# Expert rows multiplied by a gathered gate row and added into the residual in DRAM, in a one-layer inference step

### What does this kernel compute?

```python
h2 = rmsnorm(x, g_moe) * (1.0 + scale2) + shift2      # x: (1152, 1024) rows, 1024 of a prompt and 8 x 16 samples
x = x + gate2 * hier_moe(h2, w_rg, b_rg, w_re, b_re, w1, w3, w2)   # gate2: one row for the prompt, one per sample group
...
# hier_moe: each row goes to 2 of 16 experts
for e in range(N_EXPERTS):
    act = jax.nn.silu(tok @ w1[e]) * (tok @ w3[e])
    out = out + combine[:, e:e + 1] * (act @ w2[e])
...
y = rmsnorm(x, g_final)
```

### What does the change do?

The rows that leave the experts are multiplied by their gate2 row at once, and are added into x1 in DRAM, so that the last stage finds the finished sum. For this the tail works out, per slot, which gate row belongs to it (`grow`), and the nine gate rows stand in DRAM as `grow_d`. GpSimd gathers 128 gate rows per tile into `gr`. VectorE takes both halves of the result, each with a product in place of a copy; ScalarE takes none. `x1_d` gets 128 spare rows for empty slots, which are set to zero in an earlier stage in place of the whole of `moe_d`. The last stage loads one tensor, squares, takes the root and scales.

```diff
-    x1_d = scratch("x1_d", (T, D))
+    x1_d = scratch("x1_d", (T + P, D))
-    moe_d = scratch("moe_d", (T + P, D))
+    grow_d = scratch("grow_d", (NB + 1, D))
...
-                        if 2 <= k < 2 + (TT + 1) // 2:
-                            for t in (2 * k - 4, 2 * k - 3):
-                                sp.dma_start(moe_d[t * P:(t + 1) * P, :], blank[:]).then_inc(blank_out, 16)
+                            sp.dma_start(x1_d[T:T + P, :], blank[:]).then_inc(blank_out, 16)
...
-                    sp.dma_start(ada_d[5], gate_row).then_inc(gate_out, 16)
+                    sp.dma_start(grow_d, gate_row).then_inc(gate_out, 16)
...
+                    do(dve.scalar_tensor_tensor(te2[:], col(0, 1), float(P), te[:], ALU.mult, ALU.add))
+                    do(dve.tensor_scalar(te[:], te2[:], float(SEQ), None, ALU.is_ge))
+                    for b in range(1, NB):
+                        do(dve.scalar_tensor_tensor(te[:], te2[:], float(SEQ + b * NQ), te[:], ALU.is_ge, ALU.add))
+                    do(dve.tensor_copy(grow, te[:]))
...
+                    def gather_gate(n):
+                        if n >= 2:
+                            pool.wait_ge(y_gated, 2 * n - 2)
+                        pool.indirect_dma_start(gr[n % 2][:], None, grow_d, bass.IndirectOffsetOnAxis(ap=grow[:, n:n + 1], axis=0))\
+                            .then_inc(gr_in[n % 2], 16)
+
                     def add_rows(n):
-                        pool.wait_ge(y_act, n + 1)
-                        pool.wait_ge(y_dve, n + 1)
+                        pool.wait_ge(y_gated, 2 * n + 2)
                         if n:
                             pool.wait_ge(y_out, 16 * n)
-                        pool.indirect_dma_start(moe_d, bass.IndirectOffsetOnAxis(ap=dest[:, n:n + 1], axis=0), yo[n % 2][:], None,
+                        pool.indirect_dma_start(x1_d, bass.IndirectOffsetOnAxis(ap=dest[:, n:n + 1], axis=0), yo[n % 2][:], None,
                                                 compute_op=ALU.add).then_inc(y_out, 16)
...
                         if n >= 2:
                             add_rows(n - 2)
+                            if n < NT:
+                                gather_gate(n)
...
-                    def take(n):
-                        act.wait_ge(down_done, 2 * n + 1)
-                        if n >= 2:
-                            act.wait_ge(y_out, 16 * (n - 1))
-                        act.activation(yo[n % 2][:, 0:512], G[:, 4, :], ACT.Copy).then_inc(y_act, 1)
...
                     def take(n):
-                        dve.wait_ge(down_done, 2 * n + 2)
+                        dve.wait_ge(gr_in[n % 2], 16 * (n // 2 + 1))
                         if n >= 2:
                             dve.wait_ge(y_out, 16 * (n - 1))
-                        dve.tensor_copy(yo[n % 2][:, 512:1024], G[:, 5, :]).then_inc(y_dve, 1)
+                        for c in range(2):
+                            dve.wait_ge(down_done, 2 * n + 1 + c)
+                            dve.tensor_tensor(yo[n % 2][:, c * 512:(c + 1) * 512], G[:, 4 + c, :], gr[n % 2][:, c * 512:(c + 1) * 512],
+                                              ALU.mult).then_inc(y_gated, 1)
...
                     for t in range(TT):
-                        sp.dma_start(y[t][:], moe_d[t * P:(t + 1) * P, :]).then_inc(y_in[t], 16)
-                        if t >= EARLY:
-                            sp.dma_start(x1[t][:], x1_d[t * P:(t + 1) * P, :]).then_inc(x1_in[t], 16)
+                        sp.dma_start(x2[t][:], x1_d[t * P:(t + 1) * P, :]).then_inc(x2_in[t], 16)
...
-                        dve.tensor_tensor(y[t][:], y[t][:], g2[t // (TT - 1)][:], ALU.mult).then_inc(gated, 1)
...
-                        dve.tensor_tensor(x1[t][:], x1[t][:], y[t][:], ALU.add).then_inc(x2_ready, 1)
```

More of the change, by code:

```diff
@@ L29 @@
 MASKED = -1.0e30
-EARLY = 1
 LO = 32
@@ L1040, in _ @@
                     sp.wait_ge(last_out, 16)
-                    sp.wait_ge(blank_out, 16 * (TT + 1))
+                    sp.wait_ge(blank_out, 16)
                 @block.tensor
@@ L1392, in __init__, with load @@
             def __init__(self):
-                self.x1 = [sb(f"x1_{j}", [P, D]) for j in range(EARLY)]
-                self.g2 = [sb(f"g2_{j}", [P, D]) for j in range(2)]
                 self.gf = sb("gf", [P, D])
[L1396 to L1408, removed]
+                self.gf_in = sem("last_gf_in")
+            def load(self, sp):
+                sp.dma_start(self.gf[:], g_final.rearrange("(a n) -> a n", a=1).to_broadcast([P, D])).then_inc(self.gf_in, 16)
         class First:
@@ L1440, in load_down, with stage_tail @@
                   .then_inc(self.d_in[n % 2], 16)
-        def stage_tail(mhi, mlo, gate_w, gate_b, gate_row, raw, tile_expert, tile_side, token, dest, share, whi, wlo, staged, first):
+        def stage_tail(mhi, mlo, gate_w, gate_b, gate_row, raw, tile_expert, tile_side, token, dest, share, grow, whi, wlo, staged, first):
             ctx = ExitStack()
@@ L1871, in _, with stage_experts @@
                     do(dve.tensor_tensor(share, col(1, 0), share, ALU.add))
-        def stage_experts(tile_expert, tile_side, tok, dest, share, first, last):
+                    do(dve.scalar_tensor_tensor(te2[:], col(0, 1), float(P), te[:], ALU.mult, ALU.add))
[3 more added lines that the diff above has]
+                    do(dve.tensor_copy(grow, te[:]))
+        def stage_experts(tile_expert, tile_side, tok, dest, share, grow, first, last):
             ctx = ExitStack()
@@ L1890, in stage_experts @@
                 yo = [sb(f"yo{j}", [P, D]) for j in range(2)]
+                gr = [sb(f"gr{j}", [P, D]) for j in range(2)]
+                gr_in = [sem(f"gr_in{j}") for j in range(2)]
                 hg_in = first.hg_in
@@ L1895, in stage_experts @@
                 names = ("g_turned", "g_hi", "g_lo", "u_hi", "u_lo", "d_hi", "d_lo", "up_done", "sg_ready", "gated", "a_ready",
-                         "a_turned", "a_hi", "a_lo", "down_done", "y_act", "y_dve")
+                         "a_turned", "a_hi", "a_lo", "down_done", "y_gated")
                 (g_turned, g_hi, g_lo, u_hi, u_lo, d_hi, d_lo, up_done, sg_ready, gated, a_ready,
-                 a_turned, a_hi, a_lo, down_done, y_act, y_dve) = [sem("e_" + n) for n in names]
+                 a_turned, a_hi, a_lo, down_done, y_gated) = [sem("e_" + n) for n in names]
                 block = ctx.enter_context(nc.Block())
@@ L1938, in _ @@
                             load_up(n + 3, 1)
-                        if n >= 16:
-                            last.load(sp, n - 16)
+                        if n == 16:
+                            last.load(sp)
                 @block.gpsimd
@@ L1958, in _ @@
                     gather(3)
+                    gather_gate(0)
+                    gather_gate(1)
                     for n in range(NT + 2):
@@ L2002, in mm_down @@
                         if n:
-                            pe.wait_ge(y_act, n)
-                            pe.wait_ge(y_dve, n)
+                            pe.wait_ge(y_gated, 2 * n)
                         for c in range(2):
@@ L2069, in _ @@
                             high_act(n - 1)
-                        if n >= 2:
-                            take(n - 2)
                         if n + 1 < NT:
@@ L2143, in stage_final @@
                 sb, sem = holder(ctx, "final")
-                y = [sb(f"y{t}", [P, D]) for t in range(TT)]
-                x1 = last.x1 + [sb(f"x1{t}", [P, D]) for t in range(EARLY, TT)]
-                g2, gf, g2_in, gf_in = last.g2, last.gf, last.g2_in, last.gf_in
+                x2 = [sb(f"x2{t}", [P, D]) for t in range(TT)]
+                gf, gf_in = last.gf, last.gf_in
                 sqd = sb("sqd", [P, D])
                 ss = sb("ss", [P, TT])
[L2149 to L2152, removed]
+                x2_in = [sem(f"x2_in{t}") for t in range(TT)]
+                squared, rooted, inverted, o_ready, o_out = sem("squared"), sem("rooted"), sem("inverted"), sem("o_ready"), sem("o_out")
                 block = ctx.enter_context(nc.Block())
@@ L2163, in _ @@
                         dst = y_prompt[0, t * P:(t + 1) * P, :] if t < TT - 1 else y_sample.rearrange("b i n -> (b i) n")
-                        sp.dma_start(dst, x1[t][:]).then_inc(o_out, 16)
+                        sp.dma_start(dst, x2[t][:]).then_inc(o_out, 16)
                     sp.wait_ge(o_out, 16 * TT)
@@ L2169, in _ @@
                     for t in range(TT):
-                        act.wait_ge(x2_ready, t + 1)
-                        act.activation(sqd[:], x1[t][:], ACT.Square, accum_out=ss[:, t:t + 1]).then_inc(squared, 1)
+                        act.wait_ge(x2_in[t], 16)
+                        act.activation(sqd[:], x2[t][:], ACT.Square, accum_out=ss[:, t:t + 1]).then_inc(squared, 1)
                         act.wait_ge(squared, t + 1)
@@ L2176, in _ @@
                 def _(dve):
[L2177 to L2180, removed]
```

(15 more changed lines are left out.)

### What does the profiler show before the change?

One profiled execution on the slowest core, in us unless ns is written; L12 is line 12 of the kernel. 1 busy time (PEld: TensorE's weight loads), 2 busy tenths in 40 slices (PEclk: granted clock), 3 DMA queues, 4 the chain that ended last, 5 costly groups with the idle time before them and its releaser, 6 DMA issues. The chain is left out here.

```text
span 1648.9 us, 23288 instructions
## 1 busy us (share of the span) xinstructions
PE 1492.5 (91%) x8603; PEld 1314.3 (80%) x8603; DVE 927.8 (56%) x1181; ACT 747.6 (45%) x1074; POOL 170.8 (10%) x126
## 2 busy tenths in 40 slices
PE   5899999999999989888999999889986998999940
PEld 3589899999999988777899999868845876888830
DVE  7622112223333238888766735542256998999948
ACT  8622111223333236777666621221115776777723
POOL 0000000000000010000000002211101423333320
PEclk9999999999999999999999999989987999999975
DMA  8266444458666648666678334354356899999438
GB/s 296 88 159 189 121 145 141 153 156 238 208 201 195 179 136 218 145 157 153 151 176 190 83 105 151 115 192 140 111 187 216 252 334 284 274 286 274 96 55 327
DMA packets 231898, 300.03 MB, mean 182 GB/s; under 512 B 86333, under 2 KB 171429, under 8 KB 231778
## 3 DMA queue, kind: packets, MB, share of 16 engines
q1 hardware_dynamic: 222282, 263.94, 53.4%
q0 software_dynamic: 9504, 34.61, 8.8%
HBM read 264.16 MB, written 87.81 MB: 213 GB/s over the span
## 5 line engine op out<-in xcount | busy, mean ns | idle before, releaser
L751 PE MATMUL G<-hhi,proj_whi 128*128 128x384 f32 x768 | 177.8, 339 | 0.0
L751 PE MATMUL G<-hhi,proj_wlo 128*128 128x384 f32 x768 | 175.5, 336 | 0.0
L751 PE MATMUL G<-hlo,proj_whi 128*128 128x384 f32 x768 | 175.5, 336 | 0.0
L2088 DVE TENSOR_TENSOR experts_ulo<-plain,experts_uhi 128x2048 fp32r<-128x2048 f32 (+1 forms) x68 | 151.3, 2227 | 20.7 <-ACT experts_uhi L2031 19.0
L1110 PE MATMUL G<-items_WT,items_vt 128*128 128x128 f32 x1152 | 151.6, 277 | 1.3 <-DMA items_vc<-in_cache_sb_v_dram 1.3
L1110 PEld LDWEIGHTS G<-items_WT,items_vt 128*128 128x128 f32 x1152 | 142.3, 192 | 2.1 <-DMA items_vc<-in_cache_sb_v_dram 1.5
L751 PEld LDWEIGHTS G<-hhi,proj_whi 128*128 128x128 f32 x768 | 135.8, 188 | 2.3 <-DVE proj_wlo L831 1.9
L751 PEld LDWEIGHTS G<-hhi,proj_wlo 128*128 128x128 f32 x768 | 137.5, 188 | 0.0
L751 PEld LDWEIGHTS G<-hlo,proj_whi 128*128 128x128 f32 x768 | 137.5, 187 | 0.0
L2031 ACT ACTIVATE experts_uhi<-plain 128x2048 fp32r (+1 forms) x68 | 126.5, 1864 | 21.4 <-PEq L80 11.5
L1987 PE MATMUL G<-experts_uhi,experts_ghi 128*128 128x512 f32 x264 | 109.3, 414 | 8.9 <-DVE experts_glo L2093 7.6
(11 more groups left out here) (334 smaller groups left out, 2999.9 us busy)
## 6 DMA issues: line engine op xcount, KB each, us to landing
plain<-in_w_dram SPq DMA_DIRECT2D x132, 512.0 KB
plain<-in_w_dram SPq DMA_DIRECT2D x33, 1024.0 KB
proj_wraw<-in_w_ada_dram SPq DMA_DIRECT2D x24, 512.0 KB
proj_wraw<-in_w_in_dram SPq DMA_DIRECT2D x20, 512.0 KB
qkhi_d<-proj_ohi SPq DMA_DIRECT2D x16, 576.0 KB, 2.8
qklo_d<-proj_olo SPq DMA_DIRECT2D x16, 576.0 KB, 3.0
gate_d<-proj_full SPq DMA_DIRECT2D x15, 576.0 KB, 2.9
pre_raw<-in_w_ada_dram SPq DMA_DIRECT2D x16, 512.0 KB, 5.8
```

Source lines behind the costliest of these rows:

```text
L751: m = pe.matmul(G[:, g + c, 0:CH], w[r][:, k, :], a[:, k, c * CH:(c + 1) * CH], start=k == 0 and q == 0, stop=k == KD - 1 and q == 2)
L2088: dve.tensor_tensor(half(ulo[j], c)[:, part, :], raw_up(side[n], c)[:, part, :], half(uhi[j], c)[:, part, :].bitcast(F32), ALU.subtract).t ...
```

### What were the times without the change?

| what | value |
|---|---|
| median of 3 runs | 1650.41 us (1649.69 to 1652.77) |
| profiled execution, its own time | 1650.67 us |
| span of its profile | 1648.9 us |
| TensorE busy | 1492.5 us (91%) |
| VectorE busy | 927.8 us (56%) |
| ScalarE busy | 747.6 us (45%) |
| GpSimd busy | 170.8 us (10%) |
| DMA, mean | 182 GB/s |
| first VectorE split of the expert stage | at 1247.4 us |
| first load of the last stage is issued | at 1605.9 us |

### Faster or slower?

About level: a run takes 0.44% more time than it did.

The changed kernel took 1658.15 us (median of 5 runs, 1657.09 to 1660.41), 1.0044 times the time before (95% interval 1.0032 to 1.0056): 0.44% slower, 7.7 us. The profiled execution took 1657.09 us with a span of 1655.4 us, 6.5 us over the span before.

The account below looks back on a forecast made before the run. The prediction took VectorE, full beside TensorE, to bound the expert stage, with DMA bounding one patch. Its sum was 1650.4 + 20 (half) + 4 (gathers) + 1 (tail) - 18 (last stage) = 1657 us, range 1647 to 1674.

Parts of the forecast that it names:

- VectorE paces the tile, so the second half lengthens it: 33 times 0.60, 20 us: Expert stage: VectorE is the full engine, so taking ScalarE's half adds 0.60 us to each of 33 tiles, 20 us.
- A product costs what the copy did: VectorE's take: a product of the same shape costs the copy's 0.68 us, about 0.60 from start to start.
- Gathers: 1.5 us of DMA per tile, 4 us in all: Expert stage: gathering 512 KB of gate rows takes 1.5 us of DMA per tile, lengthening the DMA-bound patch by 4 us.
- The two costs were added up: Expert stage: 20 us for VectorE's added half and 4 us for the gathers were summed as separate costs.
- The last stage falls from 43 to 25 us, a gain of 18: Last stage: fewer VectorE passes and loads leave ScalarE or 23 us of DMA, plus 2 us to start and end.
- Ten small operations at the tail's end, 1 us: End of the tail, before the expert stage: about ten small added VectorE operations cost 1 us.
- The way to the other side, 1641 us: Expert stage: TensorE paces most tiles, the second half costs 8 us, gathers find room; 1641 us; any faster result had 0.12.
- Worse than forecast: Expert stage: gathers slow the scatter chain in their own queue, scatters running one after the other; no size or separate chance.

### Why was the prediction right?

The time (1657 us forecast, 1658.15 measured) and the direction were right, and the main causes are the named ones. That the number came within 1.2 us is luck: the half of the result that VectorE took over was priced 10 us too high, the gathers of gate rows 8 us too low, and the gain of the last stage 3 us too high. The kernel became 7.7 us slower because two additions to the expert stage, the half and the gathers, cost some 22 us together and the last stage gave back 15 us. With ScalarE's copy of the first half put back and no gate rows gathered after the second tile, so that nearly only the new last stage was left, the kernel took 0.9909 of the time before, 15.0 us less. With VectorE taking both halves and no gathers after the second tile it took 0.9970: the half costs 10.0 us. With everything it takes 1.0044: the gathers cost 12.2 us more. Each of these differences is known to about 3 us.

- *VectorE paces the tile, so the second half lengthens it: 33 times 0.60, 20 us.* The direction was right, the size was not. With no gate rows gathered after the second tile every ordinary tile still takes 10.11 us, against 9.65 before. But the half costs 10.0 us without the gathers and 7.4 us with them. First, a tile grew by 0.46 us, not 0.60. Before, VectorE and TensorE paced it together: of the 9.65 us VectorE needed 9.51, the shortest tile there, and in the longer tile of the timeline it started a split 0.29 us late, waiting for ScalarE, which itself waited for TensorE. The added work filled that wait first; now TensorE waits for VectorE, in 26 of the 33 tiles, 0.54 us in an ordinary one. The prediction read 49.53 us busy of 50 as a full engine and priced the whole operation. Its tile of 9.4 us (17 takes in 160 us) was a count too coarse to show the slack; the timeline gives 9.65. Second, not all 33 tiles are VectorE's. In the five tiles in which DMA is full (tiles 6 to 11) the added half costs nothing: 65.9 us with it, 66.0 with ScalarE's copy. Without gathers they are even shorter with the half than without it (56.3 us against 59.1). That the longer tiles ahead of them let the weights be loaded earlier would explain this; it was not tested by itself.

- *A product costs what the copy did.* Right: 681 ns against 682. The Trainium skill, on the page "VectorE: DVE Perf Modes", section "Why PSUM operands drop a tier", says that an f32 operation with an operand in PSUM runs at the base rate, and so would have them equal. The trace agrees, with those two times.

- *Gathers: 1.5 us of DMA per tile, 4 us in all.* The price per gather was about right: the time of the queue that carries them rose from 8.9% of 1644.2 us without the gathers to 11.3% of 1655.4 us, by 40.7 us for 31 gathers, 1.3 us each. The term was too small because the prediction set those 1.5 us against a tile's growth of 0.6 us. A tile that waits for DMA does not grow by VectorE's half, so the gather counts whole there. Measured, the gathers cost 12.2 us with both halves on VectorE and 14.9 us with ScalarE's copy put back. In the five tiles in which DMA is full they turn 56.3 us into 65.9; their queue took 7.0 us more there. What waits is the weights: ScalarE waited 14.2 us for them there, against 8.0 us without gathers and 9.4 us before. The Trainium skill has this on "DMA: Bandwidth & Descriptors", section "Issuing engines are not separate DMA queues": what GpSimd and SP issue runs on the same 16 DMA engines and interleaves. The trace agrees: beside GpSimd's gathers the wait for SP's loads rose from 8.0 to 14.2 us. Cutting the gathers to 256 bytes a row, with the same instructions in the same order, brought the kernel to 0.9990; so 8 to 9 of the 12 us go by bytes, and the rest is not settled.

- *The two costs were added up.* They are not a sum in the tile times: from the first take to the last the half costs 8.3 us alone and 3.8 us beside the gathers, and the gathers 16.5 us alone and 12.0 us beside the half. These are single profiles; the medians point the same way (10.0 and 7.4 us, 14.9 and 12.2 us), but a difference of 2.6 us is within their noise. The reason is seen in the five tiles in which DMA is full, 65.9 us with the half on VectorE and 66.0 without: a tile that waits for DMA does not feel VectorE's half.

- *The last stage falls from 43 to 25 us, a gain of 18.* It fell to 28.0 us, a gain of 15.0 (26.8 to 27.9 us in the other four kernels with the new last stage). DMA bounds it, as was said: its engines are full for 22 us, near the 23 us that were forecast. But over the whole stage they are busy 0.88 of the time and move 338 GB/s and not 409, since the first load landed 3.6 us after its issue and the stage ends with stores alone, 8.7 us of them. Two us for the start and the end were too few.

- *Ten small operations at the tail's end, 1 us.* They took 2.2 us (1239.1 to 1241.4 us), but the expert stage's first split started at 1247.1 us, where it was 1247.4 before the change: VectorE waited there for ScalarE in any case, and they cost nothing that can be seen.

- *The way to the other side, 1641 us: TensorE paces most tiles, so that the second half hides in part and costs 8 us, and the gathers find room.* The first part came nearer than the forecast: TensorE does share the pace, 0.14 of the half's 0.60 us hide in an ordinary tile, and the half cost 10.0 us. The second part failed: the gathers cost 12.2 us. Even without them the kernel took 1646 us, since the last stage gave back 15 us and not 18.

- *Worse than forecast: scatters slowed by the gathers in their queue.* A scatter landed 9.6 us after its issue in the median, before 8.7. But nothing in the expert stage waited for that except the next scatter: before its take VectorE waited only for TensorE, 3.8 us in all, and never for a scatter or a gather.

### What carries over to other kernels?

An engine that is busy 49.5 us of 50 can still wait in every second tile, for another engine that is as full. Added work fills that wait first, so compare the period of a tile with the engine's own steps, and do not go by busy shares: here 0.60 us of added work lengthened a tile by 0.46. Before data is fetched anew for each tile to save a pass at the end, look for the stretch in which DMA is already full: there the weights wait for each added byte (9.6 us for 2.6 MB here). When two costs are added to a stage with two limits, take each out alone and both together; what one costs can depend on the other.

### What did the runs show of the hardware?

A scatter that adds is dear in DMA time. Without most gate gathers the queue of the indirect DMAs took 8.9% of 1644.2 us, 146 us; 35 gathers (33 of h2 rows, two of gate rows) at the 1.3 us found above are 46 us of it, which leaves about 3 us for each of the 33 scatters of the same 512 KB. That is an estimate from the shares of the page. The last scatter of the kernel before ran with no other DMA beside it, and in those 13.9 us (1592.0 to 1605.9) the queue's line gives 25.1%, 3.5 us:

```profile
q0 software_dynamic: 144, 0.52, 25.1%
```

The single gate row that most slots share showed no penalty at this estimate: 0.52 MB in 1.3 us is 400 GB/s, close to the 409 GB/s of the last stage before. Short rows did: a gather of 256 bytes a row took 0.38 us, 0.3 of the time of a whole one for a sixteenth of the bytes.
